# The opening of a two-layer diffusion backbone: order of the first loads, and x turned ahead of the parameters

### What is the reference?

```python
sc  = jax.nn.silu(c)[:, None, :]
scc = jax.nn.silu(c_ctx)[None, None, :]
h, hc = x, ctx
for layer in range(DEPTH):
    sh1, sc1, g1, sh2, sc2, g2 = jnp.split(sc @ w_ada[layer] + b_ada[layer], 6, axis=-1)
    mod_c = jnp.split(scc @ w_ada[layer][:, :n_mod_c * D] + b_ada[layer][:n_mod_c * D], n_mod_c, axis=-1)
    xn  = modulate(rmsnorm(h,  norm1_g[layer]), sh1, sc1)        # x * (1 + scale) + shift
    xnc = modulate(rmsnorm(hc, norm1_g[layer]), mod_c[0], mod_c[1])
    bg, cg, hu, q, k, v = mixer_inputs(xn, w_in[layer], q_norm_g[layer], k_norm_g[layer])
    ...   # gated convolution and windowed attention, output projection, residual,
    ...   # then SwiGLU (layer 0) or top-2-of-8 expert SwiGLU (layer 1), residual
```

### What does the change do?

The constant table is loaded in two parts, cut at column C_ID = 1024 of 1832 (identity, ones, masks and the rest first, 404 KB; cos, sin, rotation and the matrices beside them last, 512 KB). The strips of w_ada are issued without a wait for the parameters, and the first chunk of w_in stands between the fourth and the fifth strip. PE transposes x and ctx first and the parameters after that; the copies into h stand ahead of the parameter work on ScalarE and VectorE. PE and VectorE wait for the second part of the table ahead of the first product and ahead of the first shift and gain.

```diff
 @block.sync
-            sp.dma_start(const[:, :], table).then_inc(sem("table_in"), 16)
+            sp.dma_start(const[:, C_ID:], table[:, C_ID:]).then_inc(sem("table_in"), 16)
             for b in range(2):
                 sp.dma_start(xin[:, b, :], x[0].rearrange("(b p) d -> b p d", p=P)[b]).then_inc(sem("x_in"), 16)
                 sp.dma_start(xin[:, 2 + b, :], ctx[0].rearrange("(b p) d -> b p d", p=P)[b]).then_inc(
                     sem("x_in"), 16)
-            sp.wait_ge(sem("params_in"), 14 * 16)
             for k in range(KT):
+                if k == KT // 2:
+                    load(sp, w_in_src(0, in_col(0)), first_chunk[0, "in"])
                 sp.dma_start(ada0[k // 4][:, k % 4, :], w_ada[0][k * P:(k + 1) * P, 0:2 * D]).then_inc(
                     sem(f"strip_in{k // 2}"), 16)
 
+            sp.dma_start(const[:, 0:C_ID], table[:, 0:C_ID]).then_inc(sem("table_rest"), 16)
+
             n = first_chunk[0, "in"]
-            load(sp, w_in_src(0, in_col(0)), n)
             for j in range(1, IN_CH):
                 load(sp, w_in_src(0, in_col(j)), n + j)
...
 @block.tensor
             pe.wait_ge(sem("table_in"), 16)
+            pe.wait_ge(sem("x_in"), 64)
+            for k in range(KT):
+                for b in range(NBLK):
+                    last = pe.transpose(ps[:, k, b * P:(b + 1) * P], xin[:, b, k * P:(k + 1) * P], ident)
+                last.then_inc(sem("x_ps"), 1)
+            pe.wait_ge(sem("h_loaded"), KT)
             pe.wait_ge(sem("params_in"), 14 * 16)
             pe.transpose(ps[:, 0, 0:V_ROWS], rows_b[0:V_ROWS, :], const[0:V_ROWS, C_ID:C_ID + V_ROWS])
...
-            pe.wait_ge(sem("x_in"), 64)
             pe.wait_ge(sem("params_out"), 3)
-            for k in range(KT):
-                for b in range(NBLK):
-                    last = pe.transpose(ps[:, k, b * P:(b + 1) * P], xin[:, b, k * P:(k + 1) * P], ident)
-                last.then_inc(sem("x_ps"), 1)
-            pe.wait_ge(sem("h_loaded"), KT)
             pe.wait_ge(sem("cs_wide"), 1)
             for k in range(KT):
                 ada0_pe(pe, k)
                 if k == KT // 2 - 1:
                     first_sum_pe(pe)
             strip_cols(pe, 0)
+            pe.wait_ge(sem("table_rest"), 16)
...
 @block.scalar   (behind the issues of the parameter loads)
+            for k in range(0, KT, 2):
+                act.wait_ge(sem("x_ps"), k + 1)
+                act.activation(h[:, k, :], ps[:, k, :], ACT.Copy).then_inc(sem("h_loaded"), 1)
             act.wait_ge(sem("params_ps"), 1)
...
             act.activation(cs_wide[:, :, 0:2], cs[:, :, :], ACT.Copy).then_inc(sem("cs_wide"), 1)
-            for k in range(0, KT, 2):
-                act.wait_ge(sem("x_ps"), k + 1)
-                act.activation(h[:, k, :], ps[:, k, :], ACT.Copy).then_inc(sem("h_loaded"), 1)
             norm_sq(act, (0, 0))
...
 @block.vector
             dve.memset(cs_wide[:, :, :], 0.0).then_inc(sem("cs_zero"), 1)
+            for k in range(1, KT, 2):
+                dve.wait_ge(sem("x_ps"), k + 1)
+                dve.tensor_copy(h[:, k, :], ps[:, k, :]).then_inc(sem("h_loaded"), 1)
             dve.wait_ge(sem("params_ps"), 1)
...
-            for k in range(1, KT, 2):
-                dve.wait_ge(sem("x_ps"), k + 1)
-                dve.tensor_copy(h[:, k, :], ps[:, k, :]).then_inc(sem("h_loaded"), 1)
             first_sum(dve)
             root_dve(dve, (0, 0))
             split_lo(dve, 0)
+            dve.wait_ge(sem("table_rest"), 16)
             mod_out(dve, 0)
             norm_dve(dve, (0, 0))
```

### What does the profiler show before the change?

One profiled execution on the slowest core, in us unless ns is written; L12 is line 12 of the kernel. 1 busy time (PEld: TensorE's weight loads), 2 busy tenths in 40 slices (PEclk: granted clock), 3 DMA queues, 4 the chain that ended last, 5 costly groups with the idle time before them and its releaser, 6 DMA issues.

```text
span 1279.4 us, 15447 instructions
## 1 busy us (share of the span) xinstructions
PE 1201.6 (94%) x5968; PEld 968.5 (76%) x5968; DVE 813.4 (64%) x930; ACT 594.0 (46%) x674; POOL 32.0 (3%) x64
## 2 busy tenths in 40 slices
PE   4799999899999999999997999889999999999996
PEld 2477667675888888888884877778888888888884
DVE  3636457636555544233246577568888989889896
ACT  3422248624222211222215437457766776767761
POOL 0000000100100000000000000000000000000000
PEclk9799999799999999999999999889999999999999
DMA  8764610082655553332231340439989989989980
GB/s 345 261 249 160 235 33 2 30 332 66 206 188 198 196 197 99 99 98 98 99 99 37 118 142 1 160 145 331 345 326 336 375 314 340 369 313 345 364 307 36
DMA packets 95543, 255.70 MB, mean 200 GB/s; under 512 B 6335, under 2 KB 55671, under 8 KB 91383
## 3 DMA queue, kind: packets, MB, share of 16 engines
q1 hardware_dynamic: 86080, 212.77, 46.3%
q0 software_dynamic: 8064, 41.95, 8.6%
q10 hardware_dynamic: 1334, 0.13, 0.1%
HBM read 253.77 MB, written 1.05 MB: 199 GB/s over the span
## 4 chain that ended last, share of the span: by engine, by line
PE 85%; DVE 8%; ACT 3%; DMA 2%; issue 1%; ACTq 0%; SPq 0%; DVEq 0%
PE ps L308 24%; PE ps L310 24%; PE ps L309 23%; PE ps L766 3%; DMA raw<-in_w_in_dram 2%; PE ps L734 2%; PE ps L1211 1%; PE ps L751 1%; PE ps L580 1%; PE ps L419 1%; DVE tmp L601 1%; DVE wl L281 1%; DVE xl L606 1%; DVE mwl L1195 1%; PE ps L1249 1%
## 5 line engine op out<-in xcount | busy, mean ns | idle before, releaser
L1195 DVE TENSOR_TENSOR mwl<-mraw,mwh 128x2816 fp32r<-128x2816 f32 (+1 forms) x96 | 294.4, 3087 | 33.2 <-ACT mwh L1188 33.0
L308 PE MATMUL ps<-xh,wh 128*128 128x512 f32 (+1 forms) x768 | 288.1, 375 | 19.2 <-DVE xl L606 7.9
L309 PE MATMUL ps<-xl,wh 128*128 128x512 f32 (+1 forms) x768 | 282.2, 367 | 0.0
L310 PE MATMUL ps<-xh,wl 128*128 128x512 f32 (+1 forms) x768 | 282.0, 367 | 0.0
L1188 ACT ACTIVATE mwh<-mraw 128x2816 fp32r<-128x2816 f32 (+1 forms) x96 | 245.9, 2561 | 72.7 <-PE ps L310 71.8
L281 DVE TENSOR_TENSOR wl<-raw,wh 128x2048 fp32r<-128x2048 f32 x59 | 135.2, 2291 | 194.4 <-ACT wh L275 194.2
L308 PEld LDWEIGHTS ps<-xh,wh 128*128 128x128 f32 x768 | 147.8, 192 | 56.3 <-issue 17.2
L275 ACT ACTIVATE wh<-raw 128x2048 fp32r<-128x2048 f32 x59 | 112.6, 1908 | 123.6 <-PE ps L310 91.3
L310 PEld LDWEIGHTS ps<-xh,wl 128*128 128x128 f32 x768 | 147.7, 192 | 23.4
L309 PEld LDWEIGHTS ps<-xl,wh 128*128 128x128 f32 x768 | 147.9, 193 | 22.9 <-issue 0.7
L308 PE MATMUL ps<-mwh,xg_h 128*128 128x512 f32 (+1 forms) x384 | 144.9, 377 | 1.6 <-DVE hg L1438 1.6
(11 more groups left out here) (232 smaller groups left out, 1425.6 us busy)
## 6 DMA issues: line engine op xcount, KB each, us to landing
mraw<-in_moe_w_dram SPq DMA_DIRECT2D x128, 704.0 KB, 6.5
raw<-in_ffn_w_dram SPq DMA_DIRECT2D x33, 1024.0 KB, 5.3
mraw<-in_moe_w_dram SPq DMA_DIRECT2D x24, 1024.0 KB, 6.3
mraw<-in_moe_w_dram SPq DMA_DIRECT2D x40, 512.0 KB, 7.6
strip_w<-in_w_ada_dram POOLq DMA_DIRECT2D x19, 1024.0 KB, 7.1
raw<-in_w_in_dram SPq DMA_DIRECT2D x18, 1024.0 KB, 5.4
ada<-in_w_ada_dram POOLq DMA_DIRECT2D x32, 512.0 KB, 5.4
raw<-in_w_out_dram SPq DMA_DIRECT2D x8, 1024.0 KB, 6.1
```

The lines of the kernel that those rows point to most:

```text
L308: pe.matmul(out_ap, lh, rh, start=first, stop=False)
L309: pe.matmul(out_ap, lh, rl, start=False, stop=False)
L310: return pe.matmul(out_ap, ll, rh, start=False, stop=last)
L1195: dve.tensor_tensor(mwl[:, m_slot(c), 0:n], mraw[:, m_slot(c), 0:n], mwh[:, c % 3, 0:n], ALU.subtract).then_inc(sem("mlo"), 1)
```

### How long did it take before?

| what | us |
|---|---|
| median of 3 runs (1278.01 to 1280.23) | 1279.01 |
| the profiled execution, its own time | 1281.39 |
| its span | 1279.4 |
| PE busy (94% of the span) | 1201.6 |
| VectorE busy (64%) | 813.4 |
| ScalarE busy (46%) | 594.0 |
| 32 transposes of x and ctx, first start, sum of time | 13.91, 6.62 |
| stretch 44.5 to 51: granted PE clock as a share of full speed | 0.53 |
| stretch 51 to 58: granted PE clock as a share of full speed | 1.00 |

### Did it help?

New time over old: 0.9969, so close to no change.

| | median us | ratio to before, 95% interval |
|---|---|---|
| before (18 runs) | 1279.88 | |
| after (18 runs) | 1275.62 | 0.9969 (0.9963 to 0.9976) |
| after, second measurement on another chip (10 runs; before there 1280.11) | 1278.05 | 0.9988 (0.9977 to 0.9998) |

What follows compares the result with a forecast made beforehand. PE limits the span, but the opening waits for transfers: 2.8 and 1.3 us off the stream bring normalisation from 41.97 to near 38.5. That 3.5 us off 1279.0 gives 1275.5 us, range 1272.8 to 1279.0.

Steps and rivals of the forecast that it cites:

- The stream would end 4.1 us earlier: Opening transfers: the stream that ended at 37.1 us should end near 33.0, now with the last strip.
- the filled hole: Opening transfers: strips issued at once fill about 2.5 of three slow 1.125 us slices, giving back 2.8 us.
- 512 KB of the table moved behind the strips: Opening transfers: moving this part of the constant table takes 1.3 us out of the stream at near 410 GB/s.
- 3.33 us of matmuls at the low clock: Behind the last two strips: their matmuls on PE would take 3.33 us at the low clock.
- 2.2 us of copies: Behind the strips' matmuls: copy of the row, four transposes and the gains, some 2.2 us before normalisation.
- the forecast 38.5 for the normalisation: Opening: normalisation starts near 38.5 us instead of 41.97, 3.5 us earlier, and all later work hangs on it.
- The split of the first chunk into high and low parts would leave the path: Opening: the w_in chunk comes in the middle of the strips, so its split (wh, wl) leaves the path.
- The parameters, beside the strips' 8 KB rows, would land near 20 us: Opening loads: parameters compete with the strips' 8 KB rows, land near 20 us, and squares start near 22.3.
- The path through them: Parameters, squares, sum, then four strips of matmuls ending at 34 to 37 us: as long as the transfers' path.
- The strongest way to lose: Opening: small parameter packets starved until about 27 us, normalisation near 45, time 1282 us; slower overall was given 0.09.
- The low clock at the first product would return much as before: First products on PE: the low clock there should return much as before, so no gain from it.

### Why was the prediction right, and where it was not?

The time was forecast at 1275.5 us and measured at 1275.62. The main cause of the gain is that the strips of w_ada are issued from 3.3 us on instead of waiting for the parameters (11.7 us). That filled a hole of three slices (75, 0 and 138 GB/s) in a stream of about 410. With only that wait put back, the hole returned, the last pair of strips was multiplied 2.5 us later (36.20 against 33.67 us), and the first chunk's result was copied 2.6 us later, at 56.39 us. That is the larger part of the 4.8 us that the change gains to this copy (58.61 to 53.80); the other 2.2 us come with the new order alone, in which the split of the first chunk of w_in is no longer the last thing waited for. The kernel with the wait put back took 1280.71 us, where the kernel before took 1278.91 on the same chip; its trace does not show where that loss arises.

The early issue pays only beside other parts of the change. With nothing but the wait taken out of the kernel before, it took 1292.87 us (before 1278.91 there): the parameters landed at 30.7 us, and x, which was turned behind them, waited too. With the whole change and only the chunk, whose rows are 1 KB, moved from the middle of the strips to behind them, it took 1284.63 us (before 1280.11 there). No run has the chunk in the middle and x still behind the parameters; from the 24.2 us between the parameters' landing and the normalisation in the first of these two runs I estimate a normalisation near 46 us for it (22.2 and 24.2), later than the 41.97 of before.

- **The stream would end 4.1 us earlier, near 33.0 us, by the filled hole (2.8) and by 512 KB of the table moved behind the strips (1.3): right as a sum.** The last pair of strips was multiplied from 33.67. The hole alone was worth 2.0 to 2.5 us by the run with the wait put back, against the two traces of the changed kernel. The table's part is not settled: with the table whole the first product came 0.6 to 1.0 us later, and such a mark moves by up to 1 us without an edit.
- **Behind the last strips, 3.33 us of matmuls at the low clock and 2.2 us of copies: the first term was wrong, the second near.** The clock was at full speed there and the matmuls took 1.92 us. The strips' columns were ready near 37.0, and the forecast 38.5 for the normalisation (measured 38.41) was met only because another path ended there. With the strips alone holding it, in the run with the router's load taken out of the opening's wait, the normalisation started 2.14 us behind the end of those matmuls.
- **The split of the first chunk into high and low parts would leave the path, since the chunk no longer lands last: wrong as put.** The chunk's landing no longer holds anything, but its low part on VectorE, from 35.63 to about 37.8 us, is the last work ahead of the shift and gain, since VectorE comes to it behind the sum and the reciprocal.
- **The parameters, beside the strips' 8 KB rows, would land near 20 us: mis-sized.** They landed at 22.2 and 22.6 us in the two traces, and the squares started at 23.79 instead of 22.3. The path through them was called as long as the strips', and by my estimate it is 0.5 to 0.7 us longer: with the router's load taken out of the opening's wait the packets of the 13 others had passed by 12 us, and the normalisation still started at 38.72, held by strips that came 1.0 us later in that run.
- **The strongest way to lose, parameters starved until about 27 us: it did not happen, and what prevents it was not seen.** The prediction gave the middle place of the chunk no part in this. The chunk's 1 KB rows are what let the last 613 of 1334 small packets through between 19 and 22 us; with the chunk behind the strips they came at 30.9 us and the normalisation at 47.07. The forecast for the starved case, normalisation near 45 and 1282 us, went the way of what was then measured and somewhat short of it (1284.63).
- **The low clock at the first product would return much as before: wrong.** It lasted 3.5 us into the first product instead of 6.3. That gave 1.2 us on top of the 3.6 of the earlier start: 4.8 us at the copy of the first chunk's result.

The close hit of the total owes much to chance. The forecast took 3.5 us off 1279.0, the median of three runs of before; eighteen runs gave 1279.88, and the median fell by 4.3 us: the two differences cancel. The gain itself was 3.6 us at the start of the first product, as forecast, and 1.2 from a clock that was forecast not to change. A second measurement of the same two kernels on another chip gave 1280.11 and 1278.05, 2.1 us, with the opening gained again in its trace (the copy at 54.17). That spells of low clock far behind the opening can cost as much is shown by one trace, with the table whole, where PE was granted 0.57 between 1260 and 1265 us and did 14 matmuls where the changed kernel did 23. Why the mean clock of the changed kernel was lower in the second measurement (0.972 to 0.980, against 0.976 to 0.981 in the first) is open.

### What carries over to other kernels?

A load of many small rows on one queue beside a stream of large rows on another is not priced by its bytes: count its packets and multiply by the time that the stream takes for one of its own (here 54 a microsecond beside 8 KB rows, so 613 packets need 11.4 us). Either let it finish first, or put a transfer with short rows into the stream where the small one must be in, or take out of the wait what is not needed yet. And a wait that seems to hold back a stream can protect a chain behind it: remove it only together with the reordering that takes that chain off the parameters.

### What did the runs show of the hardware?

- Two queues with work for the same DMA engines shared them one packet for one: 217 to 216 in 4 us beside 8 KB rows, 286 to 290 in 1 us beside 1 KB rows, 449 to 449 in 8 us. The small queue's rate was 54 packets a microsecond in the first case and 290 in the second. The profile puts 99% of the engines' time down to the large queue's packets in both, but its rows of 1 KB moved slower: the total fell from about 410 to 298 and 303 GB/s while they passed.
- After, the matmul engine sat idle from 15.4 to 22.3 us and was granted 0.51 of full speed (1.2 GHz) from 22.3 to 27.5, busy for 4.29 of 5.20 us; from 27.5 to 33.6, with 4.92 of 6.10 us busy, and from there to 37.4, with 2.58 of 3.80, it had the full 2.4 GHz. In the first product it stayed low for 8 matmuls in both traces of the changed kernel, with the table whole and with the chunk last, for 11 with the wait put back, 12 with the early issue alone, 13 with the router's load apart and 14 before. What sets this length was not tested.
- With nothing edited, x landed at 9.85 us in one trace and 10.82 us in another, so a mark in the opening moves by up to 1 us from run to run or from chip to chip.
- Right behind a chunk of 1 KB rows, the sync engine's next issue took long: 10.96 us for the fifth strip after the change (the other strips took 0.45 to 0.53 us each), 13.06 us for the second chunk before it, 18.04 us for the second chunk with the first chunk behind the strips. The transfer rates stayed near 400 GB/s for nearly all of that time, with earlier loads still under way. What holds the issue was not tested.
